# Gathering the token rows of two experts in one product

**Profiler page.** How to read it: one execution, slowest core, us unless ns; L and a number is a source line. 1 busy time by engine, 2 the same in 40 slices (tenths; PEclk the granted TensorE clock), 3 DMA queues, 4 the chain that set the end, 5 groups by cost and what they waited for, 6 DMA issues and landing times.

```text
span 1360.5 us, 17762 instructions
## 1 busy us (share of the span) xinstructions
PE 1312.3 (96%) x6777; PEld 1097.5 (81%) x6777; DVE 1247.5 (92%) x1080; ACT 962.2 (71%) x929; POOL 139.7 (10%) x136
## 2 busy tenths in 40 slices
PE   4999899999999999999999999999999999999997
PEld 4967799998877878888888888888888888888885
DVE  6888998887958789999999999998999998999998
ACT  5456533334546568888878797978888977879885
POOL 4099300000049000000000000000000000000000
PEclk8989899999999999999999999999999999999999
DMA  9961699987663479999999999999999999999993
GB/s 357 384 243 66 247 339 334 339 308 261 216 213 122 155 283 386 355 415 411 402 409 413 408 404 413 405 407 413 410 399 413 406 406 411 414 397 415 413 400 139
DMA packets 140721, 467.12 MB, mean 343 GB/s; under 512 B 8766, under 2 KB 10972, under 8 KB 126300
## 3 DMA queue, kind: packets, MB, share of 16 engines
q1 hardware_dynamic: 140144, 465.90, 88.6%
q10 hardware_dynamic: 492, 0.08, 0.0%
HBM read 464.90 MB, written 1.05 MB: 342 GB/s over the span
## 4 chain that ended last, share of the span: by engine, by line
PE 86%; DVE 9%; ACT 2%; issue 2%; DMA 1%; SPq 0%; DVEq 0%; ACTq 0%
PE bank L2579 7%; PE bank L2597 7%; PE bank L2584 7%; PE bank L2592 7%; PE bank L2580 7%; PE bank L2064 6%; PE bank L2066 6%; PE bank L2065 6%; PE bank L2640 4%; PE bank L2647 4%; PE bank L2642 4%; PE bank L2671 4%; PE bank L2676 3%; DVE ring_sum L1370 2%; DVE raw_low L1655 1%
## 5 line engine op out<-in xcount | busy, mean ns | idle before, releaser
L1655 DVE TENSOR_TENSOR raw_low<-raw,w_hi 128x2048 fp32r<-128x2048 f32 x118 | 266.1, 2284 | 9.9 <-ACT w_hi L818 9.6
L818 ACT ACTIVATE w_hi<-raw 128x2048 fp32r<-128x2048 f32 x118 | 224.4, 1922 | 37.7 <-PE bank L2584 32.9
L773 ACT ACTIVATE w_hi<-raw 128x2048 fp32r<-128x2048 f32 (+1 forms) x54 | 102.1, 1894 | 110.8 <-PE bank L2066 92.7
L1263 DVE TENSOR_TENSOR w_lo<-raw,w_hi 128x2048 fp32r<-128x2048 f32 (+1 forms) x54 | 124.6, 2312 | 22.0 <-ACT w_hi L773 21.6
L2064 PE MATMUL bank<-h_hi,w_hi 128*128 128x256 f32 x416 | 119.0, 286 | 0.8 <-DVE gate_m L1348 0.8
L2066 PE MATMUL bank<-h_hi,w_lo 128*128 128x256 f32 x416 | 117.7, 283 | 0.0
L2065 PE MATMUL bank<-h_lo,w_hi 128*128 128x256 f32 x416 | 117.7, 283 | 0.0
L1655 DVE TENSOR_TENSOR w_lo<-w_raw,w_hi 128x2048 fp32r<-128x2048 f32 x49 | 111.0, 2284 | 1.2 <-ACT w_hi L818 1.0
L2579 PE MATMUL bank<-w_hi,hg_hi 128*128 128x512 f32 x268 | 106.7, 398 | 1.1 <-issue 1.1
L2580 PE MATMUL bank<-w_hi,hg_lo 128*128 128x512 f32 x268 | 105.5, 394 | 0.0
L818 ACT ACTIVATE w_hi<-w_raw 128x2048 fp32r<-128x2048 f32 x49 | 93.5, 1921 | 12.1 <-PE bank L2647 8.5
(11 more groups left out here) (453 smaller groups left out, 3313.2 us busy)
## 6 DMA issues: line engine op xcount, KB each, us to landing
raw<-in_w_ex_down SPq DMA_DIRECT2D x96, 1024.0 KB, 11.1
w_raw<-in_w_ex_gate SPq DMA_DIRECT2D x69, 1024.0 KB, 11.5
raw<-in_w_ex_up SPq DMA_DIRECT2D x65, 1024.0 KB, 11.3
raw<-in_w_ada SPq DMA_DIRECT2D x48, 1024.0 KB, 7.2
raw<-in_w_ex_gate SPq DMA_DIRECT2D x35, 1024.0 KB, 12.1
more_raw<-in_w_ex_up SPq DMA_DIRECT2D x19, 1024.0 KB, 10.5
fifth_raw<-in_w_ex_up SPq DMA_DIRECT2D x19, 1024.0 KB, 10.4
raw<-in_w_in SPq DMA_DIRECT2D x12, 1024.0 KB, 9.1
```

What stands on the lines that cost most here:

```text
L773: act_e.activation(w_hi[:, s % SPLIT, 0:words], raw[:, n % RAW, 0:words], ACT.Copy).then_inc(hi_done, 1)
L818: act_e.activation(dst, src, ACT.Copy).then_inc(hi_done, 1)
L1263: dve.tensor_tensor(w_lo[:, s % SPLIT, 0:words], raw[:, n % RAW, 0:words], w_hi[:, s % SPLIT, 0:words].bitcast(F32), ALU.subtract).then_in ...
L1655: dve.tensor_tensor(lo, src, hi.bitcast(F32), ALU.subtract).then_inc(lo_done, 1)
```

**Old kernel.**

- median of 3 runs: 1361.67 us
- profiled execution, its own time: 1362.26 us
- its span: 1360.5 us
- TensorE busy: 1312.3 us (96%)
- VectorE busy: 1247.5 us (92%)
- ScalarE busy: 962.2 us (71%)
- GpSimd busy: 139.7 us (10%)
- HBM read: 464.90 MB, 342 GB/s over the span

**Task.**

```python
def moe_swiglu(h, w_router, b_router, w_gate, w_up, w_down):
    ...
    logits = (t @ w_router + b_router).astype(jnp.float32)
    top_vals, top_idx = lax.top_k(logits, TOP_K)
    top_w = jax.nn.softmax(top_vals, axis=-1)
    combine = jnp.sum(jax.nn.one_hot(top_idx, N_EXPERTS, dtype=jnp.float32) * top_w[..., None],
                      axis=1).astype(t.dtype)
    out = jnp.zeros_like(t)
    for e in range(N_EXPERTS):
        out = out + combine[:, e:e + 1] * swiglu(t, w_gate[e], w_up[e], w_down[e])
```

**Patch.** For pairs 1 to 3 both experts' rows are gathered together. The two selection matrices stand side by side in one tile of 256 columns. `y` is split into a high part (ScalarE) and a low part (GpSimd) once per pair, in the stage before the last, and the gather multiplies both parts by the 256 columns in fp32r. The gathers move earlier in the stage. The narrow expert's gathered rows go through a scratch tile, from which they are split later. The first pair's gather stays as it was.

```diff
-        sel_s = sb("sel_s", [P, G, P], where=mixed)
+        picked = sb("picked", [P, G, 2 * P], F32R, where=mixed)
         sel_ts = sb("sel_ts", [P, T], F32R, where=mixed)
-        sel = sb("sel", [P, G, P], where=mixed)
         sel_t = sb("sel_t", [P, T], F32R, where=mixed)
...
+        y_lo = sb("y_lo", [P, G, D], F32R, where=low_rows)
...
+        y_hi = sb("y_hi", [P, G, D], F32R, where=high_rows)
...
+        sel = picked[:, :, 0:P].bitcast(F32)
+        sel_s = picked[:, :, P:2 * P].bitcast(F32)
+        turned = [0]
+
+        def gathered(n, half, j):
+
+            return half + j + 1 if n == 0 else 2 + 4 * (n - 1) + 2 * half + j + 1
+
+        def rows_in_scratch():
+
+            return e_act[:, 1, :].rearrange("p (k t) -> p k t", t=HALF)
+
...
+            for p in range(PAIRS - 1):
+                for g in range(G):
+                    pool.wait_ge(ym_done, 4 + 2 * p + g + 1)
+                    pool.tensor_tensor(y_lo[:, g, :], y[:, g, :], y_hi[:, g, :].bitcast(F32), ALU.subtract).then_inc(pool_turn, 1)
...
-                act_e.wait_ge(hgl_ready, n * 2 + (half + 1))
-                act_e.activation(hg_hi[:, 4 * half:4 * half + 4, :],
-                                 bank[1 if n > 0 else 6 + half][:, :].rearrange("p (k t) -> p k t", t=P),
-                                 ACT.Copy).then_inc(hgl_high, 1)
+                if n == 0:
+                    act_e.wait_ge(hgl_ready, gathered(n, half, 0))
+                    act_e.activation(hg_hi[:, 4 * half:4 * half + 4, :], bank[6 + half][:, :].rearrange("p (k t) -> p k t", t=P),
+                                     ACT.Copy).then_inc(hgl_high, 1)
+                    return
+                for j in range(2):
+                    both = bank[1 + j][:, :].rearrange("p (k t) -> p k t", t=2 * P)
+                    part = slice(4 * half + 2 * j, 4 * half + 2 * j + 2)
+                    act_e.wait_ge(hgl_ready, gathered(n, half, j))
+                    act_e.activation(rows_in_scratch()[:, part, :], both[:, :, P:P + HALF], ACT.Copy).then_inc(hgs_ready, 1)
+                    act_e.activation(hg_hi[:, part, :], both[:, :, 0:P], ACT.Copy).then_inc(hgl_high, 1)
             def evacuate_s(n):
-                act_e.wait_ge(hgs_ready, n + 1)
-                act_e.activation(gs_pack[:, :, 0:HALF], bank[3 if n > 0 else 5][:, :].rearrange("p (k t) -> p k t", t=HALF),
-                                 ACT.Copy).then_inc(hgs_high, 1)
+                act_e.wait_ge(hgs_ready, 4 * n + 1)
+                rows = rows_in_scratch() if n > 0 else bank[5][:, :].rearrange("p (k t) -> p k t", t=HALF)
+                act_e.activation(gs_pack[:, :, 0:HALF], rows, ACT.Copy).then_inc(hgs_high, 1)
                 act_e.wait_ge(hgs_high, 2 * n + 1)
                 act_e.activation(gs_pack[:, :, P:P + HALF], gs_pack[:, :, 0:HALF].bitcast(F32), ACT.Copy).then_inc(hgs_high, 1)
+
+            def high_rows_of(p, g):
+
+                if p == 0:
+                    used((0, "L", "down", 0, 1))
+                else:
+                    act_e.wait_ge(row_added, 4 * p)
+                act_e.activation(y_hi[:, g, :], y[:, g, :], ACT.Copy).then_inc(ym_done, 1)
...
                     if u == (p - 1, "S", "down", FINAL, i) and kind == "down":
+                        act_e.wait_ge(hgs_done, p + 1)
                         silu_l(0, i)
...
-                    if u == (p, "S", "gate", FINAL, 1) and p + 1 < PAIRS:
+                    if u in ((p, "S", "down", 1, 1), (p, "S", "down", 1, 3)) and p + 1 < PAIRS:
+                        high_rows_of(p, i // 2)
+                    if u == (p, "S", "gate", FINAL, 0) and p + 1 < PAIRS:
                         evacuate_l(p + 1, 0)
-                    if u == (p, "L", "down", FINAL, 1) and p + 1 < PAIRS:
+                    if u == (p, "S", "up", FINAL, 0) and p + 1 < PAIRS:
                         evacuate_l(p + 1, 1)
                     if u == ((p, "L", "gate", 0, 3) if p > 0 else (0, "L", "up", 0, 3)):
...
-                dve.wait_ge(hgl_high, n * 2 + (half + 1))
-                part = slice(4 * half, 4 * half + 4)
-                dve.tensor_tensor(hg_lo[:, part, :], bank[1 if n > 0 else 6 + half][:, :].rearrange("p (k t) -> p k t", t=P),
-                                  hg_hi[:, part, :].bitcast(F32), ALU.subtract).then_inc(hgl_done, 1)
+                if n == 0:
+                    part = slice(4 * half, 4 * half + 4)
+                    dve.wait_ge(hgl_high, gathered(n, half, 0))
+                    dve.tensor_tensor(hg_lo[:, part, :], bank[6 + half][:, :].rearrange("p (k t) -> p k t", t=P),
+                                      hg_hi[:, part, :].bitcast(F32), ALU.subtract).then_inc(hgl_done, 1)
+                    return
+                for j in range(2):
+                    part = slice(4 * half + 2 * j, 4 * half + 2 * j + 2)
+                    dve.wait_ge(hgl_high, gathered(n, half, j))
+                    dve.tensor_tensor(hg_lo[:, part, :], bank[1 + j][:, :].rearrange("p (k t) -> p k t", t=2 * P)[:, :, 0:P],
+                                      hg_hi[:, part, :].bitcast(F32), ALU.subtract).then_inc(hgl_done, 1)
...
-                dve.tensor_tensor(gs_pack[:, :, HALF:P], bank[3 if n > 0 else 5][:, :].rearrange("p (k t) -> p k t", t=HALF),
+                rows = rows_in_scratch() if n > 0 else bank[5][:, :].rearrange("p (k t) -> p k t", t=HALF)
+                dve.tensor_tensor(gs_pack[:, :, HALF:P], rows,
                                   gs_pack[:, :, 0:HALF].bitcast(F32), ALU.subtract).then_inc(hgs_done, 1)
...
-                    if u == (p, "S", "gate", FINAL, 1) and p + 1 < PAIRS:
+                    if u == (p, "S", "gate", FINAL, 0) and p + 1 < PAIRS:
                         split_l(p + 1, 0)
-                    if u == (p, "L", "down", FINAL, 1) and p + 1 < PAIRS:
+                    if u == (p, "S", "up", FINAL, 0) and p + 1 < PAIRS:
                         split_l(p + 1, 1)
                     if u == ((p, "L", "gate", 0, 3) if p > 0 else (0, "L", "up", 0, 3)):
...
+            def gather(n, half):
+
+                pe.wait_ge(sell_done, n * 2 + 2)
+                pe.wait_ge(sels_done, n * 2 + 2)
+                pe.wait_ge(pool_turn, turned[0] + G * n)
+                for k in range(4 * half, 4 * half + 4):
+                    o = bank[1 + k % 4 // 2][:, (k % 2) * 2 * P:(k % 2 + 1) * 2 * P]
+                    for g in range(G):
+                        for part in (y_hi, y_lo):
+                            last = mm(o, part[:, g, k * P:(k + 1) * P], picked[:, g, :],
+                                      start=k % 2 == 0 and g == 0 and part is y_hi, stop=g == 1 and part is y_lo,
+                                      skip_group_check=True)
+                    if k % 2 == 1:
+                        last.then_inc(hgl_ready, 1)
...
-                            if (s, i) == (FINAL, 1) and p + 1 < PAIRS:
-                                gather_l(p + 1, 0)
+                            if (s, i) == (FINAL, 0) and p + 1 < PAIRS:
+                                gather(p + 1, 0)
+                            if (s, i) == (FINAL, 3) and p + 1 < PAIRS:
+                                pe.wait_ge(hgl_done, gathered(p + 1, 0, 1))
+                                pe.wait_ge(hgs_ready, 4 * p + 3)
+                                gather(p + 1, 1)
...
-                        if (s, i) == (FINAL, 1) and p + 1 < PAIRS:
-                            pe.wait_ge(hgl_done, p * 2 + 3)
-                            gather_l(p + 1, 1)
...
+                    if s == FINAL and p + 1 < PAIRS:
+                        pe.wait_ge(hgl_done, gathered(p + 1, 1, 1))
+                        pe.wait_ge(hgs_ready, 4 * p + 5)
...
-                        if i == 0 and s == FINAL and p + 1 < PAIRS:
-                            gather_s(p + 1)
-                        if i == (0 if s == FINAL else 1):
+                        if i == 1:
```

More of the change, by code:

```diff
@@ L383, in trunk_kernel @@
         second_below.close()
+        low_rows = ExitStack()
+        y_lo = sb("y_lo", [P, G, D], F32R, where=low_rows)
+        low_rows.close()
         routed = ExitStack()
@@ L401, in trunk_kernel @@
         first_below.close()
+        high_rows = ExitStack()
+        y_hi = sb("y_hi", [P, G, D], F32R, where=high_rows)
+        high_rows.close()
         scattered = ExitStack()
@@ L699, in _ @@
             pool.memset(chunked[0:CHUNK, P + CHUNK:2 * P], MASKED).then_inc(consts, 1)
-            turned = [0]
             def then(ins):
@@ L1716, in split_l @@
             def split_l(n, half):
-                dve.wait_ge(hgl_high, n * 2 + (half + 1))
-                part = slice(4 * half, 4 * half + 4)
-                dve.tensor_tensor(hg_lo[:, part, :], bank[1 if n > 0 else 6 + half][:, :].rearrange("p (k t) -> p k t", t=P),
-                                  hg_hi[:, part, :].bitcast(F32), ALU.subtract).then_inc(hgl_done, 1)
+                if n == 0:
[9 more added lines that the diff above has]
```

(27 more changed lines are left out.)

**Forecast.** TensorE was taken to set the pace, with VectorE and DMA close behind. Saving 3.24 us a pair, 9.7 us over three, about three quarters (7 us) was counted: 1354.5 us, range 1350.5 to 1361.5 us.

**Outcome.** Change in run time: +0.53%.

The changed kernel takes 1369.14 us in the median (1368.83 to 1371.57, 5 runs) against 1362.52 us (1361.01 to 1363.4, 5 runs): ratio 1.0053, 95% interval 1.0043 to 1.0064. It is slower, by about 7 us, where about 7 us faster was forecast.

A forecast was written before the change was run, and what follows sets the result against it.

The forecast's parts named there:

- TensorE saves 3.24 us a pair.: Gathers of three pairs: 7.08 us of gather replaced by 32 fp32r products taking 3.84 us; 9.7 us over three pairs.
- Splitting `y` goes to GpSimd, idle here.: Splitting of `y` goes to idle GpSimd and to ScalarE, which has room, busy 96.17 of 110 us; no cost in us given.
- VectorE has little: Expert pairs: VectorE's 2.45 us idle is about what TensorE gives up; it gains an instruction or two per pair.
- The 2.45 us of idle time named in the forecast: VectorE's idle time in the 40 us stretch of the gathers, where it was busy for 37.55 us.
- some of the saving comes back as waits and in transfers: Waits for low parts before the gathers, and DMA needing about 1.5% more speed; about three quarters, 7 us, remains.
- The strongest way to the other side: Closer gathers wait on evacuations; starving TensorE over 4 us in each pair gives about 1364 us; no separate chance stated.

**Why the prediction was wrong.**

The prediction was 1354.5 us, 7 us faster; the kernel became 7 us slower (ratio 1.0053). **The main cause is that GpSimd's six subtractions, meant to be free, stop VectorE.** Each lengthens one of VectorE's subtractions of weights from 2.28 to between 4.3 and 4.5 us, 12.3 us in all. With the low part's subtraction left out, the stretch that holds the three changed gathers (from the first pair's scatter preparation to the last pair's) is 12.6 us shorter than in the changed kernel, and the whole takes 1362.16 us, the time of the kernel before. With the subtraction made by VectorE itself, it takes 1363.49 us. With the splitting of `y` alone added to the kernel before, that kernel went from 1361.88 to 1373.85 us.

- *"TensorE saves 3.24 us a pair."* Right. The gather for the last pair went from 7.08 to 3.82 us, which is 9.8 us over three, and with the low part left out 8.4 to 8.8 us of it arrived between the first and the last pair.
- *"Splitting `y` goes to GpSimd, idle here."* This is the step that failed. It priced the work by the idle time of the engine that does it, and not by what that engine shares with the others. The lengths in the trace are those of two engines that alternate: GpSimd's subtraction ends 2.27 to 2.29 us after the one that VectorE was in, and VectorE's next one ends 2.14 to 2.16 us after GpSimd's, in all six cases. Both take two operands from SBUF. The Trainium skill says in "SBUF — State Buffer", section "Who interferes with whom", that a VectorE instruction with two SBUF inputs contends with a GpSimd instruction that reads SBUF, and not with one that only writes it. By that rule the subtraction had to collide and a fill not: the trace agrees, with 4.50 us beside the subtraction, and with fills in its place no VectorE subtraction over 2.30 us and 1362.92 us for the kernel.
- *"VectorE has little"* room. Right, and it is why the hold-up reached the end. VectorE idled 17.6 of 840 us of the pairs before and 9.9 in the changed kernel. The 2.45 us of idle time named in the forecast stood in the stretch of the gathers; the subtractions fell in the stretch ahead of it, where VectorE was busy for 109.5 of 110 us. With only the splitting added to the kernel before, 12 us came through.
- *That some of the saving comes back as waits and in transfers.* Right in kind. With the low part left out, the time from issue to landing of a unit of down weights rose from 10.8 to 15.7 us at nearly the same rate (409 and 411 GB/s), and ScalarE waited 15.0 us for transfers, where it had not waited for any before; the last pair became 3.0 us longer, and 4.7 where TensorE's clock fell there as well. That the DMA is at its limit is read from these traces and was not tried apart. In the changed kernel itself ScalarE waits for no transfer, so this played no part in the loss.
- *The strongest way to the other side, that gathers close together starve TensorE in each pair.* Not what happened. With the low part left out and one product of the end (the next point) put back, but all gathers and evacuations in their new places, the kernel takes 1356.58 us against 1362.13 (ratio 0.9967). A small cost of the new places is not excluded by that.
- *Not seen at all:* a line of the diff that is no part of the gathers' work. The product that adds the narrow expert's up half moved behind the second wide down unit. In the last pair, where nothing follows to hide it, VectorE and ScalarE then prepare the narrow rows after that unit instead of beside it. TensorE waits 0.84 and 2.08 us where it waited 1.17, its granted clock drops to 0.70 and 0.63 for the products after that, and the stretch to the end grows from 19.0 to 22.6 us. Put back alone, it is 19.2, and the kernel takes 1366.75 us instead of 1369.14: the smaller cause.

Added up from the traces: about 10 us saved on TensorE, about 12 lost to GpSimd's hold on VectorE, 3.6 at the end; that is some 6 us, against 6.6 between the medians. The two causes do not simply add when they are taken away. Without the subtraction the kernel gains 7.0 us, with the product put back 2.4, with both 12.6: where the product stays late and the subtraction is gone, TensorE's clock also falls in the last pair (0.66 over 5 us), and the end takes 23.8 us instead of 22.6.

**What to carry to other kernels.**

Ask of work that is moved to an idle engine what it shares with the busiest one: here GpSimd's subtraction of 1024 columns cost VectorE 2.1 us, and VectorE's own would have cost it 1.22 us (with that, the kernel took 1363.49 us instead of 1369.14). Here TensorE was busy throughout the pairs, VectorE for 98% of the time and the DMA without a break: a saving of 9.8 us on the first brought 5.5, even with the low part left out and the end as before, and a load on the second was felt at once. And read the small moves of a diff at the last round of a loop, where nothing comes after to cover them.

**What the runs showed of the hardware.**

GpSimd's length in the trace is not its hold on VectorE: by the ends of VectorE's instructions, 3.92 us stood for 1.65 us of waiting and 2.27 us of hold. On VectorE the hold shows as a longer instruction (4.32 to 4.51 us) and not as idle time. In all six cases the times fit a subtraction on GpSimd and one on VectorE, both from SBUF, that exclude each other for the whole instruction; beside GpSimd's fills of the same tile (0.96 us) no VectorE subtraction took over 2.30 us.

TensorE's clock fell at the end, after it had done little for a few microseconds. In the run with the low part left out (stretch, its length, busy us and count of TensorE, weight loads, VectorE, ScalarE and GpSimd, granted clock, DMA share and GB/s):

```profile
1338.00:1341.00 3.00, 0.65 (x5) 0.32 (x4) 2.70 (x2) 0.38 (x1) 0.00 (x0) 0.96 0.49 173
1341.00:1344.00 3.00, 2.43 (x6) 1.95 (x7) 2.96 (x6) 1.26 (x2) 0.00 (x0) 0.50 0.03 10
1344.00:1347.00 3.00, 3.00 (x9) 2.32 (x8) 0.23 (x2) 0.00 (x0) 0.00 (x0) 0.50 0.00 0
```

After 3 us with 0.65 us of work it ran at the lower level, 1.2 GHz (0.50), for six microseconds, and products of 512 columns took 0.63 us instead of 0.39. With the adding product in its old place as well, TensorE's wait there was 0.93 us and the clock stayed at 1.00. The waits differ by 2.0 us (2.92 and 0.93) and the stretches to the end by 4.9 (23.8 and 18.9): the sixteen products behind the wait took 6.5 us instead of 3.8.
